# Upper weights times both parts of h as one product of 512 columns in the first gated feed-forward too

## The chip, the cores and the metric

The kernel runs on one core of a Trainium2 chip. The metric is the device time of one execution in microseconds; a time is the median of several runs. Engines are named as in the profile: PE is the matmul engine, PEld its weight loads, DVE the vector engine, ACT the scalar engine, SP the engine that issues the DMAs.

## The reference, cut to what matters

A sequence of 256 tokens of width 1024 passes a first block (gated mixer and a relu-squared feed-forward) and a second block of two layers (differential attention with a gated feed-forward, then latent attention with a gated feed-forward), and a last norm. The change touches the gated feed-forward of the second block's first layer:

```python
def conv_ffn(h, w_up, conv_w, conv_b, w_down):
    u = h @ w_up                                   # 1024 -> 2 x 2816
    c = causal_depthwise_conv(u, conv_w, 3 taps) + conv_b
    g, val = jnp.split(c, 2, axis=-1)
    return (jax.nn.silu(g) * val) @ w_down         # 2816 -> 1024
for i in range(2):
    ...
    h = rms_norm(x, ffn_norm_g[i])
    x = x + conv_ffn(h, ffn_w_up[i], ffn_conv_w[i], ffn_conv_b[i], ffn_w_down[i])
```

## The kernel before

All large products are made of two parts of each operand, an upper one (the value rounded to fp32r) and a lower one (the rest). A product is then three matmuls: upper weights times upper h, upper weights times lower h, lower weights times upper h. The rounded h lies in `hT` as [128, 8 tiles, 2 parts, 256 tokens], so the two parts of one tile are 512 neighbouring columns.

Weights come in chunks. SP loads chunk n into one of two slots of `raw` (in the gated stages also two in `q_sb`); ACT rounds it into `whl` (`split_hi`, line 1266) and counts `hi_ready`; DVE subtracts to get the lower part (`split_lo`, line 1751) and counts `lo_ready`; PE waits for `lo_ready` and counts `chunk_used` when it has read the chunk. `whl` has four places, so `split_hi(n)` waits until chunk n-4 is used. An up chunk of a gated stage has 2048 columns, a down chunk 1024.

There are three feed-forward stages, all written by the same helpers `ffn(l, ...)`, one on each engine: l=0 is the relu-squared one of the first block (16 units), l=1 the first gated one (22 units, `N_FFN0`), l=2 the second gated one (22 units, `N_FFN1`). A unit j is 2 x 128 hidden columns: PE makes `up_unit(j)` (two blocks of 8 tiles), ACT and DVE take it out of PSUM and work on it (`unit`), and PE uses the result `z` in `down_unit(j)`. PE's order is written out by hand: up 0, mean, up 1, up 2, down 0, up 3, down 1, up 4, then in turn down j, up j+3, and at the end up 20, up 21, down 18, 19, 20, 21. Up j uses PSUM buffer q = j % 2 and waits until DVE has counted `up_read` for unit j-2.

In stages l=0 and l=2 (those in `WIDE`) the upper weights are multiplied with both parts of h in one matmul of 512 columns (line 824) into `up_sums`, and the lower weights with the upper h in one of 256 (line 826). ACT then copies the sum that came of the lower h (line 1431), DVE adds it to the other (line 2019), and a second DVE instruction scales the row by the norm (line 2021). In l=1 each tile takes three matmuls of 256 columns (lines 622 to 624) into one sum, and one DVE instruction scales it as it leaves PSUM (line 2023).

After that both gated stages do the same. For one unit the orders are:

```text
ACT  [wide: copy, 1431], 2 x conv tap 2 and bias (1439), split(0), silu (1444), round z (1452), split(1)
DVE  [wide: add, 2019], scale (2023 or 2021), split(0), 4 x tap (2034), gate (2045), split(1), rest of z (2049)
```

Here split(0) and split(1) are splits of chunks that PE needs later: on DVE unit 0 splits chunk 3 of the stage, unit 1 chunk 4, unit 2 chunks 5 and 6, unit 3 chunks 7 and 8. Chunk 4 is up 3, chunk 5 down 1, chunk 6 up 4, chunk 8 up 5.

In l=1 and l=0 the down product is `columns` (lines 622 to 624, from `lat`, which holds z); in l=2 it is `tokens` (lines 629 to 631), and there PE also puts x into the sums (line 835, `inject_x`) between up 2 and down 0. At the end of l=1 DVE splits the first two chunks of the latent attention, `N_MLA` (1280 columns) and `N_MLA + 1` (2048 columns), and then adds the sums to x (line 2081), rounds the new h (line 1826), and PE starts the latent attention from it.

Of the kernel before, what the change touches and what calls it, by code (L numbers as in the profile page):

```python
# [239 lines left out]
def build(nc, a, out):  # L240
    ctx = ExitStack()
    with ctx:
# [141 lines left out]
        final_landed, y_sum, y_sq, y_std = sem("final_landed"), sem("y_sum"), sem("y_sq"), sem("y_std")  # L384
        y_ready, y_stored = sem("y_ready"), sem("y_stored")

        WIDE = (0, 2)
        DA_SCALE, MLA_SCALE = DA_DIM ** -0.5, HEAD ** -0.5
        IN_U, IN_V, IN_BG, IN_CG, IN_XS, IN_GA, IN_GB = [D * k for k in range(7)]

# [219 lines left out]
        def _(pe):  # L610
# [5 lines left out]
            def hi_lo(act, kt):  # L616
                return act[:, kt, 0, :], act[:, kt, 1, :]

            def columns(dst, n, cols, kt, c0, m, act, start, stop):

                hi, lo = act
                mm(dst, weight(n, 0, cols, kt, c0, m), hi, start=start, stop=False, skip_group_check=True)  # L622
                mm(dst, weight(n, 0, cols, kt, c0, m), lo, start=False, stop=False, skip_group_check=True)  # L623
                return mm(dst, weight(n, 1, cols, kt, c0, m), hi, start=False, stop=stop, skip_group_check=True)  # L624
# [178 lines left out]
            def ffn(l, n0, units, kts, k):  # L803
# [3 lines left out]
                def up_unit(j, m, q, i=0, first=None):  # L807
# [8 lines left out]
                    for b, kt in order:  # L816
                        if first is not None and b == 0:
                            first(kt)
                        if l not in WIDE:
                            last = columns(up[q][:, b, :], n, PAIR, kt, b * P, P, hi_lo(hT, kt),  # L820
# [431 lines left out]
        def _(act):  # L1252
# [162 lines left out]
            def ffn(l, n0, units, k, gain=None):  # L1415
# [3 lines left out]
                def unit(j, m, i=0, ahead=None):  # L1419
# [8 lines left out]

                    if l in WIDE:
                        act.wait_ge(chunk_used, i * RING + (n0 + m + 1))  # L1430
# [4 lines left out]
                    else:  # L1435
                        last = isinstance(j, int) and j == units - 1
                        act.wait_ge(f["scaled" if l in WIDE else "up_read"], j + 1)
                        for b in range(2):
# [299 lines left out]
        def _(dve):  # L1738
# [261 lines left out]
            def ffn(l, n0, units, k, gain=None):  # L2000
                f = ffs[l]

                def unit(j, m, i=0, ahead=None):
# [12 lines left out]
                    row = t_act[:, q, :, :] if l == 0 else conv_in[:, q, :, 2:]  # L2016
                    if l in WIDE:
                        dve.wait_ge(f["low"], j + 1)
# [5 lines left out]
                    if l == 0:  # L2024
                        dve.wait_ge(f["scaled" if l in WIDE else "up_read"], j + 1)
                        stt(t_dve[:, q, :, :], t_act[:, q, :, :], 0.0, t_act[:, q, :, :], ALU.max,
# [353 lines left out]
```

## Time and profile before

| | |
|---|---|
| median of three runs | 1023.36 us (1021.95 to 1025.47) |
| profiled execution, its own time | 1024.06 us |
| its span | 1022.3 us |
| PE busy | 1004.6 us, 98% of the span |
| DVE busy | 759.6 us, 74% |
| ACT busy | 593.1 us, 58% |
| PE clock granted | 0.998 of full speed |

A busy share says how long an engine had work, not that this work set the end. The chain of work that ended last says that. PE's matmuls overlap, so the duration of one (280 ns) is not its pace; the distance of two starts is. Times in the trace count from the start of the span.

### The profile page before, as it was taken

The numbers are of one execution on the slowest core, as the hardware profiler recorded it, in microseconds if no ns is written. First come the engines' busy times: TensorE is split into PE (matmuls) and PEld (weight loads), VectorE is DVE, ScalarE is ACT, GpSimd is POOL, SyncE is SP. The second block draws the span as 40 slices with busy tenths as digits, with TensorE's granted clock in tenths as the row PEclk, the third lists the DMA queues.
The fourth block names the chain that finished last, engine by engine and source line by source line (L and its number), as shares of the span: only waits on it lengthen the run. The fifth ranks groups of instructions, "written<-read, shape, count | busy, mean of one in ns | idle before, by whom it ended". The sixth has DMA issues, their size and how long they took to land.

```text
span 1022.3 us, 18788 instructions
## 1 busy us (share of the span) xinstructions
PE 1004.6 (98%) x7236; PEld 933.9 (91%) x7236; DVE 759.6 (74%) x1015; ACT 593.1 (58%) x833; POOL 6.6 (1%) x20
## 2 busy tenths in 40 slices
PE   7999999999999999999999999999999999999997
PEld 6999999999999999977889999999998898888886
DVE  7676656457766665787779877777878888888886
ACT  7554564555544434656767655555646675666665
POOL 0000000000000000000000000000020000000000
PEclk9999999999999999999999999999999999999999
DMA  8635656545666565363464666675324584666652
GB/s 303 207 118 179 214 169 207 199 164 170 204 208 202 165 206 203 125 206 124 165 187 126 204 185 185 185 205 149 124 63 103 165 222 134 203 190 192 190 165 83
DMA packets 191264, 178.86 MB, mean 175 GB/s; under 512 B 17444, under 2 KB 169586, under 8 KB 191218
## 3 DMA queue, kind: packets, MB, share of 16 engines
q1 hardware_dynamic: 191218, 178.22, 56.2%
q8 instruction: 32, 0.52, 0.2%
q14 instruction: 14, 0.11, 0.0%
HBM read 177.15 MB, written 1.05 MB: 174 GB/s over the span
## 4 chain that ended last, share of the span: by engine, by line
PE 82%; DVE 7%; ACT 5%; DMA 4%; issue 2%; SPq 0%; ACTq 0%; DVEq 0%
PE psum L622 15%; PE psum L623 15%; PE psum L624 15%; PE psum L824 14%; PE psum L826 7%; PE psum L629 4%; PE psum L631 4%; PE psum L630 4%; DVE whl L1751 3%; ACT whl L1266 3%; DMA raw<-w_in 2%; DMA raw<-da_w_qkv 1%; PE psum L956 1%; PE psum L972 1%; PE psum L1204 1%
## 5 line engine op out<-in xcount | busy, mean ns | idle before, releaser
L1751 DVE TENSOR_TENSOR whl<-raw,whl 128x2048 fp32r<-128x2048 f32 (+2 forms) x145 | 298.2, 2062 | 86.8 <-ACT whl L1266 86.7
L1266 ACT ACTIVATE whl<-raw 128x2048 fp32r<-128x2048 f32 (+2 forms) x145 | 248.5, 1716 | 83.1 <-DMA raw<-w_in 33.2
L622 PE MATMUL psum<-hT,whl 128*128 128x256 f32 (+1 forms) x784 | 220.4, 281 | 2.4 <-DVE whl L1751 1.5
L623 PE MATMUL psum<-hT,whl 128*128 128x256 f32 (+1 forms) x784 | 219.0, 279 | 0.0
L624 PE MATMUL psum<-hT,whl 128*128 128x256 f32 (+1 forms) x784 | 218.8, 279 | 0.0
L824 PE MATMUL psum<-hT,whl 128*128 128x512 f32 x608 | 212.9, 391 | 0.0
L826 PE MATMUL psum<-hT,whl 128*128 128x256 f32 x608 | 171.4, 282 | 0.0
L622 PEld LDWEIGHTS psum<-hT,whl 128*128 128x128 f32 (+1 forms) x784 | 147.2, 188 | 3.4 <-DVE whl L1751 1.7
L623 PEld LDWEIGHTS psum<-hT,whl 128*128 128x128 f32 (+1 forms) x784 | 147.2, 188 | 0.1
L624 PEld LDWEIGHTS psum<-hT,whl 128*128 128x128 f32 (+1 forms) x784 | 147.2, 188 | 0.0
L622 PE MATMUL psum<-lat,whl 128*128 128x256 f32 (+1 forms) x512 | 144.2, 282 | 0.3 <-DVE whl L1751 0.3
L623 PE MATMUL psum<-lat,whl 128*128 128x256 f32 (+1 forms) x512 | 142.9, 279 | 0.0
L624 PE MATMUL psum<-lat,whl 128*128 128x256 f32 (+1 forms) x512 | 142.9, 279 | 0.0
L824 PEld LDWEIGHTS psum<-hT,whl 128*128 128x128 f32 x608 | 114.1, 188 | 23.9
L826 PEld LDWEIGHTS psum<-hT,whl 128*128 128x128 f32 x608 | 114.9, 189 | 0.8
L1439 ACT ACTIVATE conv_out<-conv_in,vcol 128x256 f32<-128x256 f32 x88 | 48.2, 595 | 92.3 <-DVE conv_in L2023 56.2
L622 PEld LDWEIGHTS psum<-lat,whl 128*128 128x128 f32 (+1 forms) x512 | 95.4, 186 | 2.6 <-issue 1.1
L623 PEld LDWEIGHTS psum<-lat,whl 128*128 128x128 f32 (+1 forms) x512 | 95.5, 186 | 0.1
L624 PEld LDWEIGHTS psum<-lat,whl 128*128 128x128 f32 (+1 forms) x512 | 95.4, 186 | 0.0
L2034 DVE SCALAR_TENSOR_TENSOR conv_out<-conv_in,vcol,conv_out 128x256 f32<-128x256 f32 x176 | 73.6, 480 | 8.8 <-ACT conv_out L1439 8.0
L1751 DVE TENSOR_TENSOR whl<-q_sb,whl 128x2048 fp32r<-128x2048 f32 (+1 forms) x44 | 77.1, 1752 | 0.5 <-ACT whl L1266 0.5
L1266 ACT ACTIVATE whl<-q_sb 128x2048 fp32r<-128x2048 f32 (+1 forms) x44 | 64.9, 1476 | 1.1 <-PE psum L624 1.1
(254 smaller groups left out, 1601.9 us busy)
## 6 DMA issues: line engine op xcount, KB each, us to landing
raw<-w_ff SPq DMA_DIRECT2D x32, 1024.0 KB, 5.7
raw<-w_in SPq DMA_DIRECT2D x24, 1024.0 KB, 5.1
raw<-ffn_w_up SPq DMA_DIRECT2D x44, 512.0 KB, 5.0
q_sb<-ffn_w_up SPq DMA_DIRECT2D x44, 512.0 KB, 5.1
raw<-da_w_qkv SPq DMA_DIRECT2D x12, 1024.0 KB, 5.1
q_sb<-ffn_w_down SPq DMA_DIRECT2D x22, 512.0 KB, 3.8
raw<-ffn_w_down SPq DMA_DIRECT2D x22, 512.0 KB, 3.7
raw<-w_proj_a SPq DMA_DIRECT2D x4, 1024.0 KB, 5.1
```

What stands on the lines that cost most here:

```text
L622: mm(dst, weight(n, 0, cols, kt, c0, m), hi, start=start, stop=False, skip_group_check=True)
L623: mm(dst, weight(n, 0, cols, kt, c0, m), lo, start=False, stop=False, skip_group_check=True)
L624: return mm(dst, weight(n, 1, cols, kt, c0, m), hi, start=False, stop=stop, skip_group_check=True)
L629: mm(dst, hi, w_hi, start=start, stop=False, skip_group_check=True)
L630: mm(dst, hi, w_lo, start=False, stop=False, skip_group_check=True)
L631: return mm(dst, lo, w_hi, start=False, stop=stop, skip_group_check=True)
L824: mm(up_sums[q][:, b], weight(n, 0, PAIR, kt, b * P, P), hT[:, kt], start=kt == 0, stop=False, skip_group_check=True)
L826: last = mm(up_sums[q][:, b, 0, :], weight(n, 1, PAIR, kt, b * P, P), hT[:, kt, 0, :], start=False, stop=kt == KT - 1, skip_group_check=True)
L1266: fn(whl[:, slot, 0, 0:w], landing(n)[:, 0:w], ACT.Copy).then_inc(hi_ready, 1)
L1439: ins = fn(conv_out[:, q, b, :], conv_in[:, q, b, 2:], ACT.Identity, bias=conv(3, b, j), scale=conv(2, b, j))
L1751: tt(whl[:, slot, 1, 0:w], landing(n)[:, 0:w], whl[:, slot, 0, 0:w].bitcast(F32), ALU.subtract).then_inc(lo_ready, 1)
L2034: return stt(dst, conv_in[:, q, b, t:SEQ + t], vcol[:, bass.ds(j + (conv_col(l - 1, t) + FB * b), 1)], dst, ALU.mult, ALU.add)
```

## The change

The first gated feed-forward joins the two others in `WIDE`. Nothing else is edited; all that follows comes from the branches `l in WIDE` and `l not in WIDE` of the helpers `ffn`.

```diff
-        WIDE = (0, 2)
+        WIDE = (0, 1, 2)
```

What the branch does, on PE, ACT and DVE:

```python
mm(up_sums[q][:, b], weight(n, 0, PAIR, kt, b * P, P), hT[:, kt], start=kt == 0, stop=False, ...)
last = mm(up_sums[q][:, b, 0, :], weight(n, 1, PAIR, kt, b * P, P), hT[:, kt, 0, :], start=False, ...)
...
fn(t_act[:, q, :, :], up_sums[q][:, :, 1, :], ACT.Copy).then_inc(f["low"], 1)
...
tt(row, up_sums[q][:, :, 0, :], t_act[:, q, :, :], ALU.add).then_inc(f["up_read"], 1)
tt(row, row, scale, ALU.mult).then_inc(f["scaled"], 1)
```

## Rows read from the trace of the kernel before

**Rows 1.** The page: busy time by engine, and the chain that ended last.

```profile
PE 1004.6 (98%) x7236; PEld 933.9 (91%) x7236; DVE 759.6 (74%) x1015; ACT 593.1 (58%) x833; POOL 6.6 (1%) x20
PE 82%; DVE 7%; ACT 5%; DMA 4%; issue 2%; SPq 0%; ACTq 0%; DVEq 0%
```

**Rows 2.** Windows: 17 units of l=1, then 17 units of l=2, each engine's busy time.

```profile
559.18:701.98 142.80, 142.80 (x1226) 142.80 (x1225) 112.43 (x156) 80.53 (x105) 0.00 (x0) 1.00 0.65 189
851.93:994.03 142.10, 142.10 (x749) 121.88 (x748) 122.69 (x173) 89.17 (x120) 0.00 (x0) 1.00 0.64 187
```

**Rows 3.** Timeline of PE: start us, length; first matmul of an up and of its down.

```profile
323.61 0.39 PE L824 MATMUL psum<-hT,whl 128*128 128x512 f32 x1
329.16 0.28 PE L622 MATMUL psum<-lat,whl 128*128 128x256 f32 x1
...
567.58 0.28 PE L622 MATMUL psum<-hT,whl 128*128 128x256 f32 x1
573.18 0.28 PE L622 MATMUL psum<-lat,whl 128*128 128x256 f32 x1
...
860.27 0.40 PE L824 MATMUL psum<-hT,whl 128*128 128x512 f32 x1
865.84 0.40 PE L629 MATMUL psum<-whl,lat 128*128 128x512 f32 x1
```

**Rows 4.** Timeline, front of l=1: ACT before unit 0, DVE's chunk 6, PE's up 3 and 5.

```profile
548.11 0.20 ACT L1460 ACTIVATE eps<-eps 128x1 f32<-128x1 f32 x1
563.65 2.29 DVE L1751 TENSOR_TENSOR whl<-q_sb,whl 128x2048 fp32r<-128x2048 f32 x1
559.18 0.28 PE L622 MATMUL psum<-hT,whl 128*128 128x256 f32 x1
575.98 0.28 PE L622 MATMUL psum<-hT,whl 128*128 128x256 f32 x1
```

**Rows 5.** Timeline, front of l=2: ACT, then DVE's first add, gates, chunks 4, 6, 8.

```profile
837.39 0.20 ACT L1460 ACTIVATE eps<-eps 128x1 f32<-128x1 f32 x1
837.50 0.58 ACT L1431 ACTIVATE t_act<-psum 128x512 f32<-128x512 f32 x1
838.21 0.69 DVE L2019 TENSOR_TENSOR conv_in<-psum,t_act 128x512 f32<-128x512 f32 x1 [0.64 <-ACT t_act L1431]
842.98 0.43 DVE L2045 TENSOR_TENSOR t_dve<-t_act,conv_out 128x256 f32<-128x256 f32 x1 [0.51 <-ACT t_act L1444]
845.78 2.28 DVE L1751 TENSOR_TENSOR whl<-raw,whl 128x2048 fp32r<-128x2048 f32 x1
856.38 0.42 DVE L2045 TENSOR_TENSOR t_dve<-t_act,conv_out 128x256 f32<-128x256 f32 x1 [0.87 <-ACT t_act L1444]
856.73 2.28 DVE L1751 TENSOR_TENSOR whl<-q_sb,whl 128x2048 fp32r<-128x2048 f32 x1
864.50 2.28 DVE L1751 TENSOR_TENSOR whl<-raw,whl 128x2048 fp32r<-128x2048 f32 x1
```

**Rows 6.** Timeline of PE in l=2: x is put into the sums.

```profile
845.56 3.73 PE L835 MATMUL psum<-const,xT 128*128 128x128 f32 x32
```

**Rows 7.** Timeline, end of l=1: down 18, splits of N_MLA + 1, first latent product.

```profile
713.18 0.28 PE L622 MATMUL psum<-lat,whl 128*128 128x256 f32 x1
719.04 1.92 ACT L1266 ACTIVATE whl<-raw 128x2048 fp32r<-128x2048 f32 x1 [0.24 <-PE psum L624]
721.00 2.29 DVE L1751 TENSOR_TENSOR whl<-raw,whl 128x2048 fp32r<-128x2048 f32 x1 [0.33 <-ACT whl L1266]
725.10 0.36 PE L622 MATMUL psum<-hT,whl 128*128 128x256 f32 x1 [0.56 <-DVE hT L1826]
```

**Rows 8.** Timeline, end of l=2: down 18, then unit 21's z on ACT and DVE.

```profile
1005.14 0.40 PE L629 MATMUL psum<-whl,lat 128*128 128x512 f32 x1
1012.19 0.42 ACT L1452 ACTIVATE lat<-t_dve 128x256 fp32r<-128x256 f32 x1 [0.56 <-DVE t_dve L2045]
1012.64 0.42 DVE L2049 TENSOR_TENSOR lat<-t_dve,lat 128x256 fp32r<-128x256 f32 x1 [0.48 <-ACT lat L1452]
```

## Prediction

> **What bounds the kernel now.** I read the page first. PE is busy 98% of the span and carries 82% of the chain that ended last [rows 1], so a change helps if PE issues faster or loses an idle stretch, and hurts if it makes one. Then I read the touched stage and its twin with the windows. The 17 units of l=1 from up 3 to up 20 take 142.80 us and PE is busy for all of them; the same 17 units of l=2, which is wide already, take 142.10 us, again with PE busy throughout [rows 2]. Both are PE-bound in the middle. The windows give the spare time of the helpers too: DVE works 112.43 of 142.80 us in l=1 and 122.69 of 142.10 in l=2, ACT 80.53 and 89.17. Then I read the timelines of both ends of the stage, since there DVE's order, not PE, decides when PE may go on.
>
> **PE's part.** The change replaces, for each of 22 x 16 blocks, three matmuls of 256 columns by one of 512 and one of 256: 352 matmuls and 352 weight loads fewer. The columns stay 768. What that is worth is seen in the pace of an up unit, from its first matmul to the first of the down that follows: 573.18 - 567.58 = 5.60 us for the three-matmul form, 329.16 - 323.61 = 5.55 us for the wide form of l=0, and 865.84 - 860.27 = 5.57 us for that of l=2 [rows 3]. So one 512 and one 256 take 5.55 / 16 = 347 ns and three of 256 take 350 ns: PE is paid by columns, and a merged matmul saves 3 ns or less, not a weight load. I take the l=0 value, since its down product has the form of l=1: 0.055 us a unit (5.545 unrounded over several units), between 0.03 and 0.055. PEld's busy time falls (142.80 to 121.88 us [rows 2]), but it was hidden.
>
> The Trainium skill (page "TensorE: Matmul & The Clock Gate", section "Back-to-back issue gap") gives a sustained spacing of about 131 ns for products of 512 columns with weight loads between them, and about 81 ns at 128. This trace disagrees, with 5.57 us for 16 pairs [rows 3]. By the page's figures a 256 would lie near 98 ns (an estimate, interpolated), and the 352 merges would give back some 23 us.
>
> **DVE and ACT in the middle.** Each unit gains an ACT copy of 0.6 us, which starts when the up is done, and an add of 0.69 us on DVE [rows 5]. The new waits are DVE's for `low` and for its own `up_read`. Behind them stand the splits, the taps and z. In the middle this is covered: l=2 carries the same load and PE never idles there [rows 2]. Without the cover it would cost up to 1.4 us a unit.
>
> **The front of the stage.** Here l=2 has a cover that l=1 has not: between up 2 and down 0 PE puts x into the sums for 3.7 us [rows 6]. In l=1 down 0 follows at once. I lay l=2's timeline over l=1. In both, ACT's first copy can only start behind the table loads, at 837.39 and 548.11 [rows 4, 5], so I read l=2's times with 289.28 us taken off as times of l=1. From the first add (838.21, so 548.93 in l=1) to the splits, DVE and ACT depend on each other only, since up 0, 1 and 2 are long done. That gives:
> - Chunk 4 (up 3): 845.78 + 2.28 - 289.28 = 558.78, wanted at 559.18 less 3 x 0.055. Just in time.
> - Chunk 6 (up 4): the split starts at 856.73 - 289.28 = 567.45. In l=2 the gate before it waited 0.87 us for silu, 0.36 more than the 0.51 that the same wait takes in unit 0 [rows 5]; without that excess the split starts at 567.09. It ends at 569.4 (569.7 with the excess). PE sees it a tenth later, 569.5. Before, up 4 started at 567.58 [rows 3], and its chunk was split by 563.65 + 2.29 = 565.94 [rows 4]. So up 4 starts 1.9 us later than before, bounds 1.9 and 2.3. What PE saved in the four ups ahead of it is swallowed by this wait.
> - Chunk 8 (up 5): 864.50 + 2.28 - 289.28 = 577.5, or 577.1 without the excess, wanted at 569.5 + 8.35 = 577.85. In time by some 0.6 us; before, up 5 began at 575.98 [rows 4]. From here DVE catches up: 864.50 - 856.73 = 7.8 us a unit against PE's 8.35.
>
> So there is one stall, at up 4. After it 18 ups (4 to 21) save 0.055 us each, 1.0 us (bounds 0.6 and 1.0). Down 18 then starts 1.9 - 1.0 = 0.9 us later than before.
>
> **The end of the stage.** Call T the start of down 18. Before, T is 713.18. ACT's split of N_MLA + 1 starts at T + 5.86, held only by PE's use of the old chunk, DVE's at T + 7.82, and the first latent product at T + 11.92 [rows 7]. PE has finished down 21 by T + 11.2, so the chain of the splits, not PE, decides. In the wide form unit 21 comes later: in l=2 z is rounded at 1012.19 - 1005.14 = T + 7.05 and its rest starts at T + 7.50 [rows 8]. ACT splits N_MLA + 1 only behind the rounding: 7.05 + 0.42 less 0.1 of overlap = T + 7.37, plus 1.92 is T + 9.29, and DVE's part starts at T + 9.33 instead of T + 7.82. DVE's own queue (z rest at T + 7.50, N_MLA to T + 9.3) is ready at the same moment. Everything behind it (x sums, new h, latent attention) moves by 1.5 us, bounds 1.4 and 1.6. Down 21 needs z at T + 8.4 and has it at T + 8.0. No DMA is moved against another queue: the loads hang on `lo_ready` and had landed long before they were split.
>
> **The sum.** +1.9 (up 4) - 1.0 (18 ups) + 1.5 (end) = +2.4 us, with the bounds +2.3 to +3.3. Against the profiled execution that is 1024.06 + 2.4 = 1026.5 us (span 1024.7); the profiled one stood 0.7 us over the median, so on the median of 1023.36 it is 1025.8 us, 0.23% slower. About 0.3% (3.1 us) is what a measurement of this kernel can tell from no change.
>
> **Rivals.**
> - The forecast, 1025.8, own range 1025.2 to 1026.9 with some spread of the runs on top: 0.65. Perhaps a quarter of it crosses 0.3%.
> - Slower, beyond 0.3%: DVE reaches chunk 6 later than the overlay says. The place is the split before up 4; each microsecond goes to PE one for one. The excess of 0.36 us that l=2 shows in unit 2 alone brings 1026.2; it decides from +0.7 us on, when the split ends after 570.1, because then chunk 8 at up 5 has no margin left either and a second wait may follow. With 1 us that is 1026.8 to 1027.5. For it: l=1's ACT has other loads in flight and rows of l=2 are only one sample. Against: both engines run here on fixed durations. 0.2.
> - The ends are hidden: something else gives chunk 6 in time and the latent start has cover. Then only PE's saving is left, 22 x 0.055 = 1.2 us: 1022.2, no change. Against it: 1.9 us of lateness has no spare instruction to shed. 0.11.
> - PE is paced by weight loads in l=1. One load in three less, 5.60 / 3 = 1.87 us a unit, would give 41 us: 982. For it stands PEld busy throughout l=1, against it the paces in [rows 3] and the windows of the wide stage [rows 2]. 0.04. By the Trainium skill's figures on the page named above the gain would be smaller and the time near 1000.
>
> **How the numbers follow.** Slower by over 0.3%: 0.16 of the forecast and the 0.2, 0.36. Faster: 0.04, and 0.01 for a spread of the runs. Within: the rest, 0.59. The range leaves out the load-bound case and the far half of the spread on either side: 1023.4 to 1028.0.
>
> **What would show it.** Right: windows of the middle units of l=1 at 8.35 us each with PE busy; one wait of PE of about 2 us before the first matmul of up 4, released by DVE line 1751; the first latent product at T + 13.4 instead of T + 11.9. Wrong: PE waiting at up 5 or later, or none at up 4; a 512-column product that starts less than 225 ns before the next; DVE's split of chunk 6 ending far from 569.4.

## The result, and the profile after

The changed kernel takes 1027.89 us in the median of five runs (1026.47 to 1028.50), the kernel before 1023.36. By the medians that is 4.5 us slower. The ratio over all runs, with the kernel before run beside it, is 1.0039, 95% interval 1.0028 to 1.0049, that is 4.0 us (2.9 to 5.0): somewhat beyond what a measurement of this kernel can tell. The forecast was 1025.8, 2.4 us slower, with a range of 1023.4 to 1028.0. The profiled execution took 1026.47 us with a span of 1024.7 us, which is what the prediction's sum gives for it (1026.5 and 1024.7); it was the fastest of the five. So two things are to be explained: the 2.4 us, and why the other executions take 0.8 to 2.0 us more.

The page of the changed kernel, busy time by engine and the last chain:

```profile
PE 1002.9 (98%) x6884; PEld 917.7 (90%) x6884; DVE 774.9 (76%) x1037; ACT 604.8 (59%) x855; POOL 6.6 (1%) x20
PE 78%; DVE 8%; ACT 6%; DMA 4%; issue 2%; SPq 0%; DVEq 0%; ACTq 0%
```

Against [rows 1] PE has 352 matmuls less, but only 1.7 us less busy time, and DVE and ACT have 15 and 12 us more. The shares of DVE and ACT in the chain have grown by one point each: somewhere they hold PE.

Windows of the changed kernel over 15 units of the stage, up 5 to up 20 (us, then busy us and instructions of PE, PEld, DVE, ACT, POOL, then granted clock, DMA share, GB/s):

```profile
577.05:702.25 125.20, 125.20 (x843) 115.76 (x841) 108.54 (x153) 78.78 (x106) 0.00 (x0) 1.00 0.66 193
```

125.20 / 15 = 8.35 us a unit with PE busy throughout, as forecast; before it was 142.80 / 17 = 8.40 [rows 2]. The middle of the stage is a small gain. The timeline of PE in the changed kernel shows where the loss is: up 0, up 3, up 4 and its down, up 5 and its down, down 18, the first latent product.

```profile
538.34 0.39 PE L824 MATMUL psum<-hT,whl 128*128 128x512 f32 x1
...
558.22 0.39 PE L824 MATMUL psum<-hT,whl 128*128 128x512 f32 x1
...
568.58 0.51 PE L824 MATMUL psum<-hT,whl 128*128 128x512 f32 x1 [1.75 <-DVE whl L1751]
574.25 0.28 PE L622 MATMUL psum<-lat,whl 128*128 128x256 f32 x1
577.05 0.39 PE L824 MATMUL psum<-hT,whl 128*128 128x512 f32 x1
582.60 0.28 PE L622 MATMUL psum<-lat,whl 128*128 128x256 f32 x1
...
713.34 0.28 PE L622 MATMUL psum<-lat,whl 128*128 128x256 f32 x1
726.76 0.35 PE L622 MATMUL psum<-hT,whl 128*128 128x256 f32 x1 [2.06 <-DVE hT L1826]
```

An up unit takes 582.60 - 577.05 = 5.55 us, 5.60 before [rows 3]. But up 4 stands still for 1.75 us until DVE has split its chunk, and the first latent product for 2.06 us until DVE has made the new h. From up 3 to up 4 it is 568.58 - 558.22 = 10.36 us, before 8.40 [rows 3, 4]. From down 18 to the latent product it is 13.42 us, before 11.92 [rows 7].

In the same kernel, DVE's split of chunk 6, then at the end of the stage ACT's split of N_MLA + 1 and DVE's splits of N_MLA and N_MLA + 1:

```profile
566.24 2.29 DVE L1751 TENSOR_TENSOR whl<-q_sb,whl 128x2048 fp32r<-128x2048 f32 x1
...
720.72 1.91 ACT L1266 ACTIVATE whl<-raw 128x2048 fp32r<-128x2048 f32 x1
721.19 1.48 DVE L1751 TENSOR_TENSOR whl<-raw,whl 128x1280 fp32r<-128x1280 f32 x1
722.66 2.29 DVE L1751 TENSOR_TENSOR whl<-raw,whl 128x2048 fp32r<-128x2048 f32 x1
```

Chunk 6 is ready at 568.53 and PE starts at 568.58. ACT's split of N_MLA + 1 starts at 713.34 + 7.38, the overlay said 7.37; before it was 5.86 [rows 7]. DVE's starts at 713.34 + 9.32, the overlay said 9.33; before it was 7.82.

### The profile page after: what moved, and what is told of

Same layout as the page of the kernel before. It is cut to its first block, busy times and chain, and to the rows that moved or that the text cites. A ratio compares the mean times of both kernels' runs of the same rounds, so it can differ in the third digit from the quotient of the medians.

```text
span 1024.7 us, 18147 instructions
## 1 busy us (share of the span) xinstructions
PE 1002.9 (98%) x6884; PEld 917.7 (90%) x6884; DVE 774.9 (76%) x1037; ACT 604.8 (59%) x855; POOL 6.6 (1%) x20
## 4 chain that ended last, share of the span: by engine, by line
PE 78%; DVE 8%; ACT 6%; DMA 4%; issue 2%; SPq 0%; DVEq 0%; ACTq 0%
PE psum L824 20%; PE psum L622 11%; PE psum L826 11%; PE psum L624 10%; PE psum L623 10%; PE psum L629 4%; PE psum L631 4%; PE psum L630 4%; DVE whl L1751 3%; ACT whl L1266 3%; DMA raw<-w_in 2%; DMA raw<-da_w_qkv 1%; DMA raw<-mla_w_o 1%; PE psum L972 1%; PE psum L956 1%
## 5 line engine op out<-in xcount | busy, mean ns | idle before, releaser
L824 PE MATMUL psum<-hT,whl 128*128 128x512 f32 x960 | 336.1, 391 | 1.7 <-DVE whl L1751 1.7
L826 PE MATMUL psum<-hT,whl 128*128 128x256 f32 x960 | 270.6, 282 | 0.0
L824 PEld LDWEIGHTS psum<-hT,whl 128*128 128x128 f32 x960 | 180.1, 188 | 39.0 <-DVE whl L1751 1.9
L826 PEld LDWEIGHTS psum<-hT,whl 128*128 128x128 f32 x960 | 181.4, 189 | 0.9
L622 PE MATMUL psum<-hT,whl 128*128 128x256 f32 (+1 forms) x432 | 121.4, 281 | 3.8 <-DVE hT L1826 2.5
L623 PE MATMUL psum<-hT,whl 128*128 128x256 f32 (+1 forms) x432 | 120.6, 279 | 0.0
L624 PE MATMUL psum<-hT,whl 128*128 128x256 f32 (+1 forms) x432 | 120.6, 279 | 0.0
L622 PEld LDWEIGHTS psum<-hT,whl 128*128 128x128 f32 (+1 forms) x432 | 81.0, 187 | 4.5 <-issue 2.2
L1431 ACT ACTIVATE t_act<-psum 128x512 f32<-128x512 f32 x60 | 35.6, 594 | 79.9 <-PE psum L826 79.9
L623 PEld LDWEIGHTS psum<-hT,whl 128*128 128x128 f32 (+1 forms) x432 | 81.0, 187 | 0.1
L624 PEld LDWEIGHTS psum<-hT,whl 128*128 128x128 f32 (+1 forms) x432 | 81.0, 187 | 0.0
```

Source lines behind the costliest of these rows:

```text
L824: mm(up_sums[q][:, b], weight(n, 0, PAIR, kt, b * P, P), hT[:, kt], start=kt == 0, stop=False, skip_group_check=True)
L826: last = mm(up_sums[q][:, b, 0, :], weight(n, 1, PAIR, kt, b * P, P), hT[:, kt, 0, :], start=False, stop=kt == KT - 1, skip_group_check=True)
```

## The experiments

Two theories were open after the result. "Ends": all of the loss is the wait before up 4 and the late latent start, and the middle gains 1 us. "Middle": the added copy and add cost something in every unit. A third one, "clock", was named from the start and is taken up at the end: the other executions may have lost time at a lower PE clock. To tell the first two apart, units at either end were put back into the three-matmul form while the others stayed wide. The edit is the same in all of these kernels; FRONT and TAIL say how many units at the start and at the end are narrow, and `front(l)` is FRONT in this stage and 0 elsewhere (narrow units use the first bank of `up_sums[q]`):

```diff
+        FRONT, TAIL = 3, 0
+        def is_wide(l, j, units):
+            return l != 1 or not (isinstance(j, int) and (j < FRONT or j >= units - TAIL))
...
-                        if l not in WIDE:
-                            last = columns(up[q][:, b, :], n, PAIR, kt, b * P, P, hi_lo(hT, kt),
+                        if not is_wide(l, j, units):
+                            last = columns(up_sums[q][:, 0, b, :], n, PAIR, kt, b * P, P, hi_lo(hT, kt),
...
-                    if l in WIDE:
+                    wide = is_wide(l, j, units)
+                    if wide:
...
-                        dve.wait_ge(f["low"], j + 1)
+                        dve.wait_ge(f["low"], j + 1 - front(l))
```

**The changed kernel again (e1_wide_all).**

> The changed kernel once more, as the measure for the others. Theory 'ends' (one wait of PE before up 4, worth 1.9 us, and a latent start 1.5 us later after down 18, against 1 us that PE gains in 18 ups): 2.4 us over the kernel before in the median. Rival 'middle' (the added copy and add cost something in every unit, which the profiled execution did not show since it was the fastest of its five): 4.5 us over, as first measured. Rival 'clock': the excess over 2.4 us comes and goes with the granted clock of the runs, 0.995 against 0.999.

1027.16 us (1026.58 to 1029.22, 5 runs), ratio 1.0041 (1.0027 to 1.0054). The loss repeats: 3.6 us over the kernel before by the medians, 4.2 by the ratio, between the 2.4 of "ends" and the 4.5 of "middle". The fastest two of its executions (1026.58 and 1026.76) have granted clocks of 0.999 and 0.997, the slowest 0.995.

**FRONT, TAIL = 3, 0 (e2_front_narrow).**

> Units 0, 1 and 2 of the first gated stage in the three-matmul form, 3 to 21 wide. Ends: no wait before up 4; down 18 starts about 1.9 + 0.1 us earlier than in the changed kernel, minus nothing, so the time is 1.8 us below the changed kernel; the end still costs 1.5 us. Middle: only 3 of 22 units are cheaper, 0.5 us below. If ACT's copy for unit 3 is late behind the front, a small wait at up 5 would show.

1024.70 us (11 runs), ratio 1.0017 (1.0006 to 1.0027): 2.5 us below the changed kernel. Timeline of PE: up 4, down 18, first latent product.

```profile
566.46 0.39 PE L833 MATMUL psum<-hT,whl 128*128 128x512 f32 x1
...
711.10 0.28 PE L631 MATMUL psum<-lat,whl 128*128 128x256 f32 x1
724.51 0.35 PE L631 MATMUL psum<-hT,whl 128*128 128x256 f32 x1 [2.05 <-DVE hT L1836]
```

The wait before up 4 is gone, and the latent product still comes 13.41 us after down 18, as "ends" says. From up 0 to the latent product the trace has 2.0 us less than the changed kernel (186.43 for 188.42), where 1.8 were expected.

**FRONT, TAIL = 0, 1 (e3_last_narrow).**

> Only unit 21 in the three-matmul form, 0 to 20 wide. Ends: the wait before up 4 stays; the latent attention starts at about 12.2 us after down 18 instead of 13.4 (12.0 would be the kernel before; unit 20's late rounding of z keeps 0.2 to 0.4 us), 1.1 to 1.4 us below the changed kernel. Middle: 0.1 us below.

1024.89 us (11 runs), ratio 1.0017 (1.0008 to 1.0026). One narrow unit of 22 gives back 2.3 us in the median, more than the 1.1 to 1.4 expected; in the trace, from up 0 to the latent product, it is 1.3 us. PE's timeline, same three places:

```profile
569.37 0.50 PE L833 MATMUL psum<-hT,whl 128*128 128x512 f32 x1 [1.74 <-DVE whl L1761]
...
714.18 0.28 PE L631 MATMUL psum<-lat,whl 128*128 128x256 f32 x1
726.22 0.36 PE L631 MATMUL psum<-hT,whl 128*128 128x256 f32 x1 [0.68 <-DVE hT L1836]
```

The latent product comes 12.04 us after down 18 (13.42 wide, 11.92 before), and the wait before up 4 is as long as it was.

**FRONT, TAIL = 3, 1 (e4_ends_narrow).**

> Units 0 to 2 and 21 narrow, 3 to 20 wide: 18 units keep all that the change adds. Ends: no wait before up 4, latent start within 0.4 us of the kernel before, and PE's 18 x 0.055 = 1.0 us is kept, so 3.0 us below the changed kernel and 0 to 1 us below the kernel before. Middle: still some 3.5 us over the kernel before.

1022.48 us (11 runs), ratio 0.9992 (0.9983 to 1.0001). With 18 of 22 units still wide the loss is gone, so "middle" is out. The distance to the changed kernel is 4.7 us where 3.0 were expected and the trace has 3.3: as in e2 and e3, the medians give back more than the trace. In its trace the first latent product stands 185.11 us after up 0 (185.95 before, 188.42 in the changed kernel).

```profile
539.20 0.28 PE L631 MATMUL psum<-hT,whl 128*128 128x256 f32 x1
567.58 0.39 PE L833 MATMUL psum<-hT,whl 128*128 128x512 f32 x1
...
712.27 0.28 PE L631 MATMUL psum<-lat,whl 128*128 128x256 f32 x1
724.31 0.36 PE L631 MATMUL psum<-hT,whl 128*128 128x256 f32 x1 [0.67 <-DVE hT L1836]
```

**The narrow kernel with a busier DVE (e6_narrow_busy_front).** The kernel before, with work for DVE that nobody reads:

```diff
                         tt(row, up[q][:], scale, ALU.mult).then_inc(f["up_read"], 1)
+                        if isinstance(j, int) and j < 3:
+                            for k in range(2):
+                                tt(hf[:, 4 + 2 * k:6 + 2 * k, :], xT[:, 0:2, :], xT[:, 2:4, :], ALU.add)
```

> The kernel before, three-matmul form throughout, with two DVE adds of 128x512 that nobody reads behind the scaling of units 0, 1 and 2 (1.3 us a unit, what the wide form adds there). Theory 'DVE's queue sets up 4': chunk 6 is split some 3.9 us later than in the kernel before, PE waits 2.1 to 2.4 us before up 4, the stage ends that much later and the time is 2.2 to 3.5 us over the kernel before (the upper end if the clock falls after the wait). Rival 'the wide products themselves cost PE': no wait, no change, within 1 us.

1026.20 us (11 runs), the kernel before beside it 1024.24 (15 runs); ratio 1.0016 (1.0006 to 1.0027). Chunk 6 and up 4:

```profile
566.76 2.28 DVE L1751 TENSOR_TENSOR whl<-q_sb,whl 128x2048 fp32r<-128x2048 f32 x1
...
569.10 0.38 PE L622 MATMUL psum<-hT,whl 128*128 128x256 f32 x1 [0.78 <-DVE whl L1751]
```

DVE's time alone makes a wait at up 4, with not one wide product in the stage. The sizes were missed: the wait is 0.78 us where 2.1 to 2.4 were expected, and the time is 1.6 us over by the ratio and 2.0 by the medians where 2.2 to 3.5 were expected. I expected chunk 6 to come 3.9 us later, and it came 2.6 us later (27.10 us after up 0 in place of 24.50). Two adds take 1.20 us, 3.6 for three units, and in units 0 and 2 DVE had waited for silu, so the added work filled those pauses first, some 0.5 us each. The wide form moves chunk 6 by 3.4 us (27.90): 0.8 us because the first add waits for ACT's copy behind the table load, 2.2 us for the three added instructions (0.73 us each from start to start), and 0.2 us in each of units 1 and 2, where the add waits for its copy once more. None of this falls into a pause. Up 4 moved by 1.0 us for 2.6, and by 1.8 us for 3.4: the slack is 1.6 us in both.

The trace of this run holds a second loss, which the added work does not explain. From up 4 to down 18 it takes 147.09 us, before 145.60, with PE never waiting. Up 5 and its down:

```profile
577.69 0.28 PE L622 MATMUL psum<-hT,whl 128*128 128x256 f32 x1
583.34 0.28 PE L622 MATMUL psum<-lat,whl 128*128 128x256 f32 x1
```

An up unit takes 5.65 us where it took 5.60 [rows 3]: the starts of two matmuls are 117.8 ns apart instead of 116.7, at a granted clock of 1.00. The same two paces stand in other traces and in code that no edit touched: between 155 and 245 us from the start of the span the three-matmul products go at 117.8 ns in the profiled executions of the kernel before, e1 and e3, and at 116.7 in all ten others. What decides between them is open. So an execution can be a microsecond or more longer for this alone, and e6 shows by its trace, not by its median, what DVE's work costs.

**One narrow unit in front (e8_first_narrow), FRONT, TAIL = 1, 0.**

> Only unit 0 in the three-matmul form. In the changed kernel chunk 6 comes 3.4 us later than before over three wide units, about 1.2 us each; up 4 had 1.5 us to spare before. So with two wide units in front: chunk 6 is 2.2 us later than before, and PE waits 0.6 us before up 4 (start to start 0.8 instead of 2.0).

One execution, 1024.02 us. Its time alone says nothing; its trace is what counts. The split of chunk 6 starts 26.34 us after up 0, 1.8 us later than before, and PE waits 0.24 us. Expected were 2.2 and 0.6, since I had given each of the three units the same share:

```profile
567.14 0.50 PE L833 MATMUL psum<-hT,whl 128*128 128x512 f32 x1 [0.24 <-DVE whl L1761]
```

With 0, 1 and 3 narrow units in front the wait is 1.75, 0.24 and 0 us. Units 1 and 2 together delay chunk 6 by 1.8 us when wide, unit 0 by another 1.6.

**Three products into two sums (e7_three_products).** The changed kernel, with the 512 columns as two matmuls in this stage:

```diff
-                        mm(up_sums[q][:, b], weight(n, 0, PAIR, kt, b * P, P), hT[:, kt], start=kt == 0, stop=False, ...)
+                        for part in range(2):
+                            mm(up_sums[q][:, b, part, :], weight(n, 0, PAIR, kt, b * P, P), hT[:, kt, part, :],
+                               start=kt == 0 and part == 0, stop=False, skip_group_check=True)
```

> The changed kernel with the same two sums, the same copy and adds, but in the first gated stage the upper weights times the two parts of h as two matmuls of 256 columns, not one of 512. Theory 'PE is paid by columns': an up unit takes 5.60 us instead of 5.55, so 18 x 0.055 = 1.0 us more than the changed kernel. Rival 'a weight load saved is time saved': an up unit takes clearly more than 5.6 us and the kernel is several us slower than the changed one.

1027.75 us (5 runs), ratio 1.0037 (1.0023 to 1.0050), not to be told from the changed kernel in the median, where 1.0 us more was expected. All five executions have granted clocks of 0.998 or 0.999, most of those of the changed kernel lower ones, which can hide 1 us, as the next runs show. In the trace an up unit takes 583.54 - 577.94 = 5.60 us, and down 18 starts 176.00 us after up 0, in the changed kernel 175.00: 1.0 us, as expected.

```profile
577.94 0.39 PE L826 MATMUL psum<-hT,whl 128*128 128x256 f32 x2
...
583.54 0.28 PE L622 MATMUL psum<-lat,whl 128*128 128x256 f32 x1
```

So the merge is worth 0.055 us a unit: one matmul and one weight load less save 3 ns together. One more thing in this trace: behind its second wait, from 729.3 to 732.7, the granted clock is 0.52, of which more below.

**The waits filled (e5_filled_waits, e9_filled_short).** The remaining question was the 0.8 to 2 us by which most executions exceed the profiled one. Each execution reports its mean granted clock. Over the 16 executions of the changed kernel (the result, e1 and e10 below) three had 0.999 and took 1026.5 to 1026.6 us; five had 0.997, median 1027.4, though one of them, at 1024.8, is the fastest of all; eight had 0.995, median 1028.4. No execution of the kernel before among the 27, 15 and 20 run beside the experiments was under 0.998. (A mean of 0.998 can still hold one short stretch at half clock, as e7's profiled execution shows; 0.997 and 0.995 were seen for no kernel without a long wait of PE.) So to the third theory, "clock": PE sometimes comes back from its long wait at the lower level. To test it without shortening the waits, products that nobody reads were laid into them:

```diff
+            def idle_products(count):
+                for _ in range(count):
+                    mm(up[0][:, 0, :], ident, cos_mla, start=True, stop=True, skip_group_check=True)
...
+                    if l == 1 and isinstance(j, int) and j == 4:
+                        pe.wait_ge(f["up_read"], 3)
+                        idle_products(7)
...
             ffn(1, N_FFN0, FB, 1, FFN0)
+            pe.wait_ge(ffs[1]["up_read"], FB)
+            idle_products(8)
```

> The changed kernel, all of it kept, with products that nobody reads laid into PE's two waits: 7 of a 128x128 constant with 256 columns before up 4, 8 before the first latent product. They should end about when PE may go on. Theory 'clock' (after an idle stretch of 2 us PE often comes back at half clock, 1.2 GHz, for a stretch, and that is what the medians have over the profiled execution): the granted clock is 0.998 or more in nearly every run, and the median falls by 1 us or more, to 1026 or 1026.5; the two waits go on costing what they cost in the trace. Rival 'no clock': the products change nothing, 1027.2 to 1027.9.

1027.15 us (5 runs), ratio 1.0036 (1.0023 to 1.0050), every execution at 0.998 or more. The clock did what was expected and the median did not. Each of these products is two matmuls in the trace with starts 217 ns apart, so 0.43 us a product (not the 0.40 that the next expectation gives); they ran too long, and up 4 and the latent product started 0.9 and 1.0 us later than in the changed kernel. Of these the 0.9 us stay; the 1.0 us are made up behind the latent start, where the first product of the scores stands 39.81 us after it and not 40.86. One execution at a clock of 1.000 took 1029.33 us, so not every long time is the clock's. With 4 and 5 products in place of 7 and 8:

> As the run with filled waits, but 4 and 5 of the unread products instead of 7 and 8. They took 0.40 us each there and ran 0.9 and 1.0 us past the moment when PE could have gone on. Now they should end inside the waits. Theory 'clock': up 4 and the first latent product start as in the changed kernel (30.2 us after up 0, 13.4 us after down 18), no execution shows a granted clock under 0.998, and the median is 2.4 to 3.0 us over the kernel before, 1 us or more below the changed kernel run beside it. Rival 'no clock': the same as the changed kernel, 3.6 to 4.5 us over.

1026.25 us (8 runs), the kernel before beside it 1023.25 (20 runs); ratio 1.0030 (1.0019 to 1.0040), all eight at 0.998 or more. Up 4 starts 30.25 us after up 0 (30.24 in the changed kernel) and the latent product 13.41 us after down 18, so the delays are all there and no execution shows the lower clock. PE's timeline of the filled waits (8 and 10 matmuls for 4 and 5 products):

```profile
565.85 1.89 PE L806 MATMUL psum<-const 128*128 128x256 f32 x8
567.74 0.50 PE L832 MATMUL psum<-hT,whl 128*128 128x512 f32 x1
...
723.69 2.32 PE L806 MATMUL psum<-const 128*128 128x256 f32 x10
725.90 0.36 PE L622 MATMUL psum<-hT,whl 128*128 128x256 f32 x1
```

**The changed kernel beside it (e10_wide_again).**

> The changed kernel once more, beside the filled one. 'Clock': some executions under 0.998, their times 1.5 us or more over those that are not; the median 3.5 to 4.5 us over the kernel before. 'No clock': times and granted clocks have nothing to do with each other.

1027.79 us (6 runs), ratio 1.0038 (1.0025 to 1.0052), five of six executions at 0.997 or 0.995. The filled kernel beside it is 1.5 us faster in the median, but the intervals of the two ratios overlap, and one execution at 0.997 took 1024.82 us, below the 1026.53 of the one at 0.999, which was not expected. What the clock costs is therefore read from the trace. The profiled execution, at 0.995 with a span of 1027.2 us, shows it. PE's timeline (up 4 and its down, the latent start, and the first product of the latent attention's scores), and windows within up 4 and behind the latent start (the granted clock is the third number from the end):

```profile
569.83 0.50 PE L824 MATMUL psum<-hT,whl 128*128 128x512 f32 x1 [1.76 <-DVE whl L1751]
577.05 0.28 PE L622 MATMUL psum<-lat,whl 128*128 128x256 f32 x1
...
729.57 0.35 PE L622 MATMUL psum<-hT,whl 128*128 128x256 f32 x1 [2.06 <-DVE hT L1826]
...
770.59 0.38 PE L971 MATMUL psum<-k_sb,q_sb 128*128 128x128 f32 x2
```

```profile
570.60:574.00 3.40, 3.40 (x13) 2.91 (x12) 3.04 (x6) 2.36 (x3) 0.00 (x0) 0.50 0.84 246
731.00:734.40 3.40, 3.40 (x18) 3.40 (x17) 3.33 (x7) 3.24 (x8) 0.00 (x0) 0.50 0.58 216
```

Shortly after each wait of PE of about 2 us the granted clock is at half, the 1.2 GHz level. Up 4 then takes 7.22 us; in the first profile, at full clock, it took 574.25 - 568.58 = 5.67. That is 1.55 us for this stretch, and PE makes none of it up: down 18 is late by the same amount. The stretch behind the latent start costs much less. There the first product behind `N_MLA` comes 0.7 us late (7.25 us after the start for 6.52), but its waits in the next 41 us, 0.43 us in the first profile, are gone here, and the first score product stands 770.59 - 729.57 = 41.02 us after the latent start, 40.86 in the first profile: 0.2 us are left. Together that is 1.7 us, and the medians at 0.995 and at 0.999 are 1.8 us apart.

Not all of the difference between two executions is the clock's. Four profiled executions in parts (us):

| | up 0 starts at | up 0 to latent product | from there to the end | span |
|---|---|---|---|---|
| before | 539.15 | 185.95 | 297.2 | 1022.3 |
| changed, first profile | 538.34 | 188.42 | 297.9 | 1024.7 |
| changed, e10 | 539.59 | 189.98 | 297.7 | 1027.2 |
| waits filled, e9 | 537.49 | 188.41 | 297.2 | 1023.1 |

Of the 2.5 us between e10 and the first profile 1.6 arise in the stage and 1.25 before it, in code that no edit touched, and 0.3 come back behind it. The starts of up 0 lie over 2.3 us in all thirteen traces.

**The most wide units that cost nothing (e11_two_last_narrow), FRONT, TAIL = 2, 1.**

> Units 0, 1 and 21 narrow, 2 to 20 wide: the most wide units that should cost nothing. With one wide unit in front chunk 6 is 1.2 us later than before and up 4 has 1.5 us to spare, so PE does not wait; the stage keeps 19 x 0.055 = 1.0 us, the latent start is 12.0 us after down 18 (11.9 before). 0.9 us below the kernel before, 3.5 us or more below the changed kernel. If the middle units cost something that the trace hides, it is not below the kernel before.

1023.50 us (11 runs), ratio 1.0004 (0.9995 to 1.0013). In the trace no wait before up 4, and the latent product 185.06 us after up 0, 0.9 us less than before. In the median this gain isn't there: the -0.9 us expected lie outside the interval, which begins at -0.5 us. The profiled execution shows where such a gain can go: 73 us behind the latent start PE waits 1.22 us for ACT, which had waited 2.34 us for the load of `mla_w_o`. The longest wait for that load is between 0.6 and 2.3 us in the other traces. e4 and e11 are the same kernel but for one unit, one a little below and one a little above the kernel before: neither can be told from it.

## Why the prediction was right, point by point

- **PE's part.** Right. 5.55 us an up unit, 8.35 us a unit. From up 4 to down 18 it is 144.76 us where it was 145.60 [rows 3, 7], 0.84 less and not 1.0: the first products after a wait are slower, up 4 took 5.67 us. The rival of the weight loads is out, by e7 directly: its stage has those loads back and is 1.0 us longer, not 41.
- **The middle.** Right: PE busy throughout, and e4 shows that 18 wide units cost nothing.
- **The front.** Right in place, releaser and size. By the overlay the split of chunk 6 starts 27.94 us after up 0; it started after 27.90. Up 4 is 1.8 us late (1.9 forecast) and up 5 does not wait: its chunk is split 0.7 us ahead of it. The prediction said 0.6; its own times give 0.35 with the excess and 0.7 without. The excess of 0.36 us seen once in l=2 did not come, so the rival of a later DVE was not what made the time exceed 0.3%.
- **The end.** Right: 13.42 us after down 18, 13.4 forecast, and the split of ACT at 7.38 for 7.37.
- **The sum.** 1.8 - 0.8 + 1.5 = 2.5 us in the trace, 2.4 forecast. The median moved by 4.5, and by 3.6 and 4.5 in the repeats. What was missing is a term for PE's clock behind a wait: the sum took a wait to cost its length, and up to 1.7 us came on top. With the waits filled the excess over the kernel before is 3.0 us (1.9 to 4.1 by the interval), and the three executions of the changed kernel at 0.999 stand at 3.1 us over 1023.36. The 0.5 us over the sum is within the interval.
- **What held by luck.** The median lies 2.1 us over the forecast, outside its own range of 1025.2 to 1026.9, and only 0.1 us inside the stated range. The upper part of that range stood there for the spread of the runs and for a later DVE, which did not come; the clock, which did, was nowhere in it. The outcome "slower by over 0.3%", to which I gave 0.36, came for another reason than its rival gave. That the profiled span agrees with the sum to a tenth is luck too: up 0 began 0.8 us earlier than in the profile before, and the part behind the latent start was 0.7 us longer, where ACT waited 2.17 us for the load of `mla_w_o`, 0.8 more than before.

Left open: why e7, which has nearly the same two waits (1.70 and 1.99 us), had no execution under 0.998 in five and one stretch at half clock in its trace, while the changed kernel had 13 of 16. With only the wait at the end (e2) it was 4 of 11, with only that at the front (e3) 1 of 11. Whether a given wait is followed by the lower level is not settled by its length alone.

## What to carry to other kernels

A form that is free in one stage may not be in its twin: read what the twin has and the other lacks (here 3.7 us of products between the first ups and downs), lay its timeline over, and compare each due time. When work moves from the bound engine to an idle one, count it at the ends of the stage, where that engine's queue and not its busy share decides. Price a wait of the matmul engine higher than its length where matmuls bound what follows, and read one profiled execution in parts before you set it against another: here the parts that no edit touched differed by up to 2.3 us.

## What the runs showed of the hardware

- One matmul of 512 columns and one of 256 take 347 ns with their two weight loads, three of 256 with three loads 350 ns: the columns are paid, and a load more costs 3 ns or less.
- The same three-matmul code ran at 116.7 ns a matmul in some stretches and at 117.8 in others, at a granted clock of 1.00. In e6 that made 1.5 us of its stage.
- After a PE wait of 1.75 to 2.06 us the granted clock was often at the 1.2 GHz level for a stretch: 1.55 us dearer in up 4, where PE bounds, and 0.2 us in the end behind the latent start, where it doesn't. With the waits filled by unread products no execution of 13 was under 0.998. The Trainium skill (page "TensorE: Matmul & The Clock Gate", section "HAM oscillation — how this bites in real kernels") describes a kernel whose clock falls with each DMA wait of some 3 to 5 us; here waits of 2 us did it, in some executions and not in others.
- A 128x128 by 256-column product of full fp32 constants was two matmuls in the trace and took 0.43 us, where one of fp32r parts took 0.117; it isn't a fine filler.
